# Where a fused decoder block selects experts for its first tiles, and beside which gathers the next group's front runs

## The edit

The stages top, pick and index of group 0 for heads 1 to 7 are made for one tile at a time: tile 0's stand over u units 0 to 22, and tile 1's over u units 20 to 46, where one stage for both tiles stood over the first 22 units. The EARLY stages of group 1 stand over u units 14 to 52 (before 2 to 28), its 12 query and keys stages over 52 to 57 and its selection over 57 to 78 (before, all of LATE over 28 to 76). For group 2, EARLY stands over 57 to 92 (before 44 to 92), query and keys over 92 to 108, and selection over 108 to 140 (before, all of LATE over 92 to 140). Group 3 keeps EARLY over 108 to 156; its query and keys stand over 156 to 172, its selection over 172 to 204. The order of the u and v units is written more briefly and stays the same. The diff, cut to its core:

```diff
@@ -76,9 +76,8 @@
 QN = 4
 NU = SLOTS // QN
 LAG = 3
-EARLY_AHEAD = 84
-LATE_AHEAD = 36
-LATE_INTO = 12
+
+FRONT_AT = {1: (14, 52, 57, 78), 2: (57, 92, 108, 140)}
 
 
 DENSE = ()
@@ -90,25 +89,26 @@
 DENSE_FROM = 211
 
 
+def selection(t):
+
+    return [(k, t, h) for h in range(1, PH) for k in ("top", "pick", "index")] + [("turnidx", t, 0)]
+
+
+def index_stage(g, t, h):
+
+    return ("index", t if g == 0 and h else None, h)
+
+
 def program():
 
 
     total = TILES * NU
-    timed = [(a, 0, ("u", a // NU, a % NU)) for a in range(total)]
-    first = [t for t in ROWED if t < 6]
-    count = len(first) * NU
-    for k in range(count):
-        if not DENSE:
-            tau = NU + LAG + k
-        elif k < count - 16:
-            tau = NU + LAG + (192 - NU - LAG) * k / (count - 16)
-        else:
-            tau = 192 + 2 * (k - count + 16)
-        timed.append((tau + 0.5, 1, ("v", first[k // NU], k % NU)))
-    for k in range(2 * NU):
-        timed.append((7 * NU + LAG + k + 0.5, 1, ("v", 6 + k // NU, k % NU)))
-    timed.sort()
-    units = [u for _, _, u in timed]
+    units = []
+    for a in range(total + NU + LAG):
+        if a < total:
+            units.append(("u", a // NU, a % NU))
+        if a >= NU + LAG:
+            units.append(("v", (a - NU - LAG) // NU, (a - NU - LAG) % NU))
     at = {u: p for p, u in enumerate(units)}
     front = {}
 
@@ -124,11 +124,14 @@
         for a in range(first, end):
             front.setdefault(at[("u", a // NU, a % NU)], []).extend(stages[cut[a - first]:cut[a - first + 1]])
     spread([("front", 0, s) for s in LATE[:12]], 0, 1)
-    spread([("front", 0, s) for s in LATE[12:]], 0, 22)
+    for t, first, end in ((0, 0, 22), (1, 20, 46)):
+        spread_units([("front", 0, s) for s in selection(t)], first, end)
     for g in range(1, GROUPS):
         u0 = 2 * g * NU
-        spread_units([("front", g, s) for s in EARLY], max(2, u0 - EARLY_AHEAD), u0 - LATE_AHEAD)
-        spread_units([("front", g, s) for s in LATE], u0 - LATE_AHEAD, u0 + LATE_INTO)
+        e0, l0, k0, l1 = FRONT_AT.get(g, (u0 - 84, u0 - 36, u0 - 20, u0 + 12))
+        spread_units([("front", g, s) for s in EARLY], e0, l0)
+        spread_units([("front", g, s) for s in LATE[:12]], l0, k0)
+        spread_units([("front", g, s) for s in LATE[12:]], k0, l1)
     out = [("front", 0, s) for s in EARLY] + [("load", 0, 0)]
     before = {t: at[("v", t, 0)] - 2 for t in ROWED}
     for p, (kind, tile, i) in enumerate(units):
...
                 if kind == "u" and slot % TOPK == 0:
-                    pool.wait_ge(dve_made, dve_count(g, ("index", None, slot // TOPK), "index"))
+                    pool.wait_ge(dve_made, dve_count(g, index_stage(g, t, slot // TOPK), "index"))
...
                 elif kind == "pick":
                     act.wait_ge(dve_made, dve_count(g, stage, "picks"))
-                    act.activation(expg[:], expg[:], ACT.Exp).then_inc(act_made, 1)
+                    some = slice(0, GT) if t is None else slice(t, t + 1)
+                    act.activation(expg[:, some], expg[:, some], ACT.Exp).then_inc(act_made, 1)
...
                 elif kind == "top":
-
+                    tiles = range(GT) if t is None else (t,)
                     dve.wait_ge(act_made, act_count(g, ("keys", None, n), "scores"))
                     dve.sem_inc(passed, 1)
                     sixteen_largest([(scores[:, tt, 2 * n + half], top_v[:, tt, half], top_i[:, tt, half])
-                                        for tt in range(GT) for half in range(2)])
+                                        for tt in tiles for half in range(2)])
                     dve.sem_inc(dve_made, 1)
                 elif kind == "pick":
-
-                    for tt in range(GT):
+                    tiles = range(GT) if t is None else (t,)
+                    some = slice(tiles[0], tiles[-1] + 1)
+                    for tt in tiles:
                         ins = dve.tensor_tensor(cands[:, tt, n].rearrange("p (a b) -> p a b", a=TOPK),
                                                 top_v[:, tt, 0].unsqueeze(2).to_broadcast([P, TOPK, TOPK]),
                                                 top_v[:, tt, 1].unsqueeze(1).to_broadcast([P, TOPK, TOPK]), ALU.add)
                     ins.then_inc(dve_step, 1)
                     dve.wait_ge(dve_step, next_step())
                     dve.sem_inc(passed, 1)
-                    sixteen_largest([(cands[:, tt, n], pick_v[:, tt], pick_i[:, tt]) for tt in range(GT)])
-                    dve.tensor_tensor(expg[:], pick_v[:], pick_v[:, :, 0:1].to_broadcast([P, GT, TOPK]),
+                    sixteen_largest([(cands[:, tt, n], pick_v[:, tt], pick_i[:, tt]) for tt in tiles])
+                    dve.tensor_tensor(expg[:, some], pick_v[:, some], pick_v[:, some, 0:1].to_broadcast([P, len(tiles), TOPK]),
                                              ALU.subtract).then_inc(dve_step, 1)
                     dve.wait_ge(dve_step, next_step())
                     dve.sem_inc(dve_made, 1)
                 elif kind == "index":
-
-                    both = GT * TOPK
+                    tiles = range(GT) if t is None else (t,)
+                    some, nt = slice(tiles[0], tiles[-1] + 1), len(tiles)
                     slots = slice(n * TOPK, (n + 1) * TOPK)
-                    ring = slice((g % 2) * GT, (g % 2) * GT + GT)
-                    dve.tensor_scalar(part[:, :, 0], pick_i[:], 4, None, ALU.logical_shift_right)
-                    dve.tensor_scalar(part[:, :, 1], pick_i[:], 15, None, ALU.bitwise_and)
-                    dve.tensor_copy(top_if[:], top_i[:]).then_inc(dve_step, 1)
+                    ring = slice((g % 2) * GT + tiles[0], (g % 2) * GT + tiles[-1] + 1)
+                    dve.tensor_scalar(part[:, some, 0], pick_i[:, some], 4, None, ALU.logical_shift_right)
+                    dve.tensor_scalar(part[:, some, 1], pick_i[:, some], 15, None, ALU.bitwise_and)
+                    dve.tensor_copy(top_if[:, some], top_i[:, some]).then_inc(dve_step, 1)
                     dve.wait_ge(dve_step, next_step())
 
...
```

More of the change, by code:

```diff
@@ L701, in front @@
                 elif kind == "turnidx":
-                    pe.wait_ge(dve_made, dve_count(g, ("index", None, PH - 1), "index"))
+                    pe.wait_ge(dve_made, dve_count(g, index_stage(g, t, PH - 1), "index"))
                     bank, free = bank_of(g, stage)
@@ L866, in front @@
                     if n == 0 and g:
-                        act.wait_ge(dve_made, dve_count(g - 1, ("index", None, PH - 1), "index"))
+                        act.wait_ge(dve_made, dve_count(g - 1, index_stage(g - 1, GT - 1, PH - 1), "index"))
                     drain_to(g, stage, 0, scores[:, :, 2 * n:2 * n + 2, :],
@@ L1210, in front @@
                 elif kind == "index":
-                    both = GT * TOPK
+                    tiles = range(GT) if t is None else (t,)
+                    some, nt = slice(tiles[0], tiles[-1] + 1), len(tiles)
                     slots = slice(n * TOPK, (n + 1) * TOPK)
-                    ring = slice((g % 2) * GT, (g % 2) * GT + GT)
-                    dve.tensor_scalar(part[:, :, 0], pick_i[:], 4, None, ALU.logical_shift_right)
-                    dve.tensor_scalar(part[:, :, 1], pick_i[:], 15, None, ALU.bitwise_and)
-                    dve.tensor_copy(top_if[:], top_i[:]).then_inc(dve_step, 1)
+                    ring = slice((g % 2) * GT + tiles[0], (g % 2) * GT + tiles[-1] + 1)
+                    dve.tensor_scalar(part[:, some, 0], pick_i[:, some], 4, None, ALU.logical_shift_right)
+                    dve.tensor_scalar(part[:, some, 1], pick_i[:, some], 15, None, ALU.bitwise_and)
+                    dve.tensor_copy(top_if[:, some], top_i[:, some]).then_inc(dve_step, 1)
                     dve.wait_ge(dve_step, next_step())
                     if n:
-                        hot = cands[:, :, n - 1:n + 1].rearrange("p t h c -> p t (h c)")
+                        hot = cands[:, some, n - 1:n + 1].rearrange("p t h c -> p t (h c)")
                     else:
@@ L1225, in front @@
                     dve.tensor_tensor(
-                        hot_s, part[:, :, :, :].rearrange("p t w s -> p t (w s)").unsqueeze(3).to_broadcast(
-                            [P, GT, 2 * TOPK, TOPK]),
+                        hot_s, part[:, some].rearrange("p t w s -> p t (w s)").unsqueeze(3).to_broadcast(
+                            [P, nt, 2 * TOPK, TOPK]),
                         const[:, C_IOTA:C_IOTA + 16].unsqueeze(1).unsqueeze(1).to_broadcast(
-                            [P, GT, 2 * TOPK, TOPK]), ALU.is_equal).then_inc(dve_step, 1)
+                            [P, nt, 2 * TOPK, TOPK]), ALU.is_equal).then_inc(dve_step, 1)
                     dve.wait_ge(dve_step, next_step())
-                    for tt in range(GT):
-                        hot_w = hot[:, tt].rearrange("p (w s j) -> p w s j", w=2, j=TOPK)
+                    for tt in tiles:
```

(17 more changed lines are left out.)

## The program it belongs to

```python
def peer_ffn(hn, w_query, sub_keys_1, sub_keys_2, expert_u, expert_v):
    ...
    q = (hf @ w_query).reshape(T, PEER_HEADS, 2, PEER_HALF)
    s1 = jnp.einsum('thc,kc->thk', q[:, :, 0], sub_keys_1, preferred_element_type=F32)
    s2 = jnp.einsum('thc,kc->thk', q[:, :, 1], sub_keys_2, preferred_element_type=F32)
    v1, i1 = lax.top_k(s1, PEER_TOPK)
    v2, i2 = lax.top_k(s2, PEER_TOPK)
    ...
    top_score, pick = lax.top_k(cand_score, PEER_TOPK)
    expert_index = jnp.take_along_axis(cand_index, pick, axis=-1)
    gate = jax.nn.softmax(top_score, axis=-1)
    ...
        u = expert_u[ib]
        a = jnp.einsum('td,thkd->thk', xb, u, preferred_element_type=F32)
        coef = gb * jax.nn.gelu(a, approximate=False)
        vv = expert_v[ib]
        return jnp.einsum('thk,thkd->td', coef.astype(vv.dtype), vv)
```

## Baseline

| What | Before |
|---|---|
| Median time | 3596.61 us |
| Profiled execution: time, span | 3596.75 us, 3594.4 us |
| TensorE busy | 2225.6 us (62%) |
| VectorE busy | 1991.6 us (55%) |
| GpSimd busy | 1954.5 us (54%) |
| ScalarE busy | 351.2 us (10%) |
| Moved by DMA | 1279.01 MB, mean 356 GB/s |
| Bytes of the gathers' queue | 1075.19 MB |
| Chain that ended last | TensorE 31%, DMA 30%, GpSimd 15%, VectorE 14% |

### Profiler output for the unedited kernel

The page is one execution under the profiler, slowest core; times in us unless marked ns, Lnnn a source line. Parts: engine busy times, 40 slices in busy tenths (PEclk is TensorE's granted clock), DMA queues, the critical chain, the costliest instruction groups (busy, mean ns, idle before and its releaser), DMA issues.

```text
span 3594.4 us, 27569 instructions
## 1 busy us (share of the span) xinstructions
PE 2225.6 (62%) x8762; PEld 982.4 (27%) x8762; DVE 1991.6 (55%) x4736; ACT 351.2 (10%) x756; POOL 1954.5 (54%) x2064
## 2 busy tenths in 40 slices
PE   7998777956676687555676687555433333333354
PEld 4545534433232232222332332232100000000011
DVE  2213787665687864454587764454788644444300
ACT  1211122110101210000011210000001000000000
POOL 0001222236556565566656665567777777777775
PEclk9999987987788798767788898876655655555678
DMA  4244765779999999999999999999999999999998
GB/s 164 94 144 170 288 230 200 270 300 407 395 386 397 359 405 405 408 407 409 393 382 405 357 405 405 408 407 410 409 405 404 405 407 405 410 407 409 407 410 347
DMA packets 390047, 1279.01 MB, mean 356 GB/s; under 512 B 35280, under 2 KB 40400, under 8 KB 389904
## 3 DMA queue, kind: packets, MB, share of 16 engines
q0 software_dynamic: 295376, 1075.19, 75.9%
q1 hardware_dynamic: 88912, 181.61, 13.9%
q10 hardware_dynamic: 5616, 20.45, 1.4%
HBM read 1264.53 MB, written 12.58 MB: 355 GB/s over the span
## 4 chain that ended last, share of the span: by engine, by line
PE 31%; DMA 30%; POOL 15%; DVE 14%; issue 8%; ACT 1%; DVEq 0%; POOLq 0%; ACTq 0%; SPq 0%
DMA rows<-in_peer_v,indexT 23%; PE work L520 16%; POOL rows L506 15%; PE vsum L721 9%; DMA rows<-in_peer_u,index_of 7%; DVE rows L1275 5%; PE work L685 3%; PE work L514 1%; DVE arena L950 1%; DVE top_i L948 0%; DVE top_i L954 0%; DVE arena L1088 0%; ACT arena L759 0%; PE work L697 0%; DVE pick_i L948 0%
## 5 line engine op out<-in xcount | busy, mean ns | idle before, releaser
L1275 DVE CUSTOM_DVE_ANT_0 rows<-rows,hn_now 128x1024 f32<-128x1024 f32 x1024 | 1225.0, 1219 | 818.7 <-DMA rows<-in_peer_u,index_of 789.0
L506 POOL DMA_INDIRECT rows<-in_peer_u,index_of x1024 | 972.3, 950 | 1291.4 <-PE vsum L721 409.1
L721 PE MATMUL vsum<-rows,zcoef 128*32 128x512 f32 x4096 | 774.1, 894 | 1035.9 <-DMA rows<-in_peer_v,indexT 1034.4
L506 POOL DMA_INDIRECT rows<-in_peer_v,indexT x1024 | 976.0, 953 | 327.7 <-issue 292.0
L520 PE MATMUL work<-arena 128*128 128x512 f32 (+1 forms) x2176 | 964.4, 600 | 47.4 <-DVEq L1072 18.3
L721 PEld LDWEIGHTS vsum<-rows,zcoef 128*32 128x32 f32 x4096 | 153.9, 141 | 1557.1 <-issue 1552.2
L520 PEld LDWEIGHTS work<-arena 128*128 128x128 f32 x2176 | 419.2, 197 | 580.6 <-issue 549.5
L759 ACT ACTIVATE arena<-work 128x512 f32<-128x512 f32 (+1 forms) x256 | 150.3, 587 | 1469.6 <-PE work L520 515.6
L685 PE MATMUL work<-arena 128*128 128x256 f32 x1024 | 245.8, 401 | 9.7 <-issue 8.9
L685 PEld LDWEIGHTS work<-arena 128*128 128x128 f32 x1024 | 205.3, 204 | 66.9 <-issue 36.4
L514 PE MATMUL work<-const,arena 128*128 128x128 f32 x488 | 89.8, 346 | 204.0 <-DVE arena L1097 64.3
(11 more groups left out here) (137 smaller groups left out, 1207.2 us busy)
## 6 DMA issues: line engine op xcount, KB each, us to landing
arena<-in_w_in SPq DMA_DIRECT2D x44, 2048.0 KB, 13.0
arena<-in_peer_w_query SPq DMA_DIRECT2D x16, 2048.0 KB, 19.7
arena<-in_w_ret_branch SPq DMA_DIRECT2D x8, 2048.0 KB, 15.2
arena<-in_w_out SPq DMA_DIRECT2D x8, 2048.0 KB, 16.0
rows<-in_peer_u,index_of POOLq DMA_INDIRECT x1024, 9.0
rows<-in_peer_v,indexT POOLq DMA_INDIRECT x1024, 9.2
arena<-in_x SPq DMA_DIRECT2D x16, 512.0 KB, 19.7
arena<-in_w_att_branch SPq DMA_DIRECT2D x4, 2048.0 KB, 12.0
```

Source lines behind the costliest of these rows:

```text
L506: pool.indirect_dma_start(rows[:, n % RING], None, table, bass.IndirectOffsetOnAxis(ap=places, axis=0),).then_inc(row_landed[n % RING], 16)
L721: last = pe.matmul(vsum[half][32 * j:32 * j + 32, :], zcoef[:, j, i % 8], rows[:, n % RING, half * CW:(half + 1) * CW], start=(i == 0), st ...
L1275: dve.tensor_tensor_reduce(out=rows[:, n % RING], in0=rows[:, n % RING], in1=hn_now[:], scale=1.0, scalar=0.0, op0=ALU.mult, op1=ALU.add, ...
```

## A guess before measuring

Gathers were taken to bound the kernel from about 800 us, with transfers idling from 400 to 800 us behind VectorE. 93 us gained less 30 given back, about 60 us, gave 3535 us, range 3485 to 3580.

## Measured

The edit cost 0.77% of the run time.

The changed kernel takes 3625.8 us (median of four runs, 3618.74 to 3626.66), the kernel before 3596.76 us beside it. The ratio is 1.0077 with a 95% interval of 1.006 to 1.0095: 29 us slower. The profiled execution took 3625.37 us.

The account below looks back on a forecast made before the run.

Parts of the forecast that it names:

- What bounds the kernel: Gathers bound it from about 800 us; from 400 to 800 us some 150 us of transfer idle, GpSimd waiting 248 us.
- The first 14 u units done about 90 us after 400 us: Ahead of group 1's EARLY, 14 u units run with tile 0's selection only, about 90 us after 400 us.
- 79 units done by 960 us, a gain of 93 us: By about 960 us 79 units done instead of about 61: 18 units at 5.2 us, 93 us gained.
- The stretch that was put at 400 us: Group 1's EARLY beside 38 u and 17 v units: near TensorE's limit, about 400 us, holding 55 units instead of 26.
- the query and keys stages behind it: Five pairs of units with group 1's query and keys, behind its EARLY: about 70 us.
- All later transfers shift earlier by that, less 30 us for the squeezed front of group 2: After about 960 us all transfers keep the 93 us lead, less 30 us given back: about 60 us faster.
- The squeezed front: Group 2's EARLY in 35 pairs, not 48: some 450 us, TensorE near 90% busy, transfers waiting an estimated 30 us.
- The strongest way to the other side: Group 2's packed EARLY and group 1's query and keys make TensorE's queue the limit: 600 us, not 450; 3640 us; slower 0.05.
- Selection by tile: Small selection instructions double in number, perhaps 10 us of VectorE, partly hidden.

## Review

### Why the prediction was wrong

**The measured outcome and its cause.** The prediction was 3535 us, 60 us faster; the kernel took 3625.8 us, 29 us slower. The main cause is that the change packs two pieces of work too tightly beside the gathers after u unit 57: group 2's EARLY stages (from both mixers to the first two heads' keys) into 35 pairs of a u and a v unit (four gathers each) instead of 48, and group 1's selection of experts into 21 units instead of about 31. With both spread out again (EARLY over units 57 to 105, the selection over 57 to 88, group 3's front moved along), and all else as changed, the kernel took 3581.2 us, 45 us less and 16 us faster than the kernel before. Room for the fronts of groups 2 and 3 alone gave 3596.45 us (29 us back), and the wider selection alone 3606.68 us (19 us back). What this does in the machine: from 1000 to 1500 us the DMA rate is 354 GB/s instead of 392, and GpSimd waits 178 us instead of 118 for TensorE's v sums to release row buffers, while TensorE waits 3 us instead of 75 for rows. TensorE's other idle time, inside the stages of the fronts, is 113 us instead of 63, and the v sums (TensorE's sums over the rows that the v units fetch) stand behind these stages in its list. With both pieces spread out these four figures were 388 GB/s, 114.5 us, 61 us and 71 us.

**What bounds the kernel: right.** The prediction said that transfers bound the kernel from about 800 us on, and that between 400 and 800 us they idle because GpSimd waits for buffers that VectorE has yet to read. In the changed kernel that wait (370 to 800 us) fell from 248 to 186 us, and the rate from 400 to 800 us rose from 252 to 277 GB/s.

**The first 14 u units done about 90 us after 400 us: right.** Group 1's first stage, which stands at unit 14, started on TensorE at 494 us.

**79 units done by 960 us, a gain of 93 us: wrong, and this is the step that failed first.** By 960 us the changed kernel had issued 280 gathers, 70 units, against the 247 of the kernel before, so it was 8 units ahead and not 18; at 1000 us it was 9.5. The stretch that was put at 400 us, group 1's EARLY beside 55 units "near TensorE's limit", took about 450 (494 to 946 us), and the query and keys stages behind it 86 instead of 70, to 1032 us. And the step counted gathers where it had to count bytes of all queues: at 1000 us the gathers were 20.3 MB ahead, the weights 9.8 MB behind. The true lead was 10.5 MB, 26 us at 400 GB/s. That is the term mis-sized by 67 us.

**All later transfers shift earlier by that, less 30 us for the squeezed front of group 2: wrong by a missing term.** After 1000 us the changed kernel lost 56 us of bytes, from 26 us ahead to 30 us behind. The squeezed front was named, and its 30 us were about right: giving room back returned 29 us, though that run moved group 3's front as well, and the squeeze put alone into the kernel before cost 19 us. What was left out is that the change also packs group 1's selection, nearly all of it VectorE work, into 21 units; before, it stood beside group 2's EARLY too, but over 31. Spreading that alone returned 19 us. By the sum of busy time neither shows: TensorE was 77% busy, VectorE 64% in that stretch; group 2's EARLY, foreseen at 450 us and near 90% busy, took 502 us, from 1045 to 1547 us. With these terms the sum would have been 26 gained, 29 and 19 lost and some 8 more after 1500 us, which makes 30 us slower. It is made after the fact: the 29 and the 19 are what two runs gave back, and both together gave back 45 and not 48.

**The strongest way to the other side: the right mechanism in one of its two parts.** It said that the packed EARLY of group 2 and the five pairs with group 1's query and keys make TensorE's in-order queue the limit, so that v sums free no buffers. The first happened. The second didn't: while those query matmuls ran, the DMA rate was 404 to 407 GB/s. Its time, 3640 us, doesn't follow from its own terms (93 us of lead less 150 us give about 3654 us), so that it lies near the measured 3625.8 us is partly luck. It was given a chance of 5%, too little for a path whose price the prediction had itself put at a third of the expected gain.

**Selection by tile** was held to cost little. With the change's fronts it is even worth about 10 us (3636.1 us in a single run with both tiles selected at once over the first 22 units). But put alone into the kernel before, with the two tiles' selections over 12 units each beside group 1's EARLY, it cost 25 us, all before 1000 us, and the kernel took 3621.85 us. What made it dear there was not separated.

**TensorE's idle start** (103 us, from 391 to 494 us, before group 1's first stage) was not named in the prediction. Beginning group 1's EARLY at unit 2 gave 3614.39 us, 11 us back, and with room for groups 2 and 3 as well 3589.4 us. It is a second, smaller term, not the cause.

What stays open: how much of the 19 us of the packed selection passes through VectorE's list and how much through ScalarE's, which waits for each pick stage in turn; and where the 8 us go that are lost from 1500 to 2300 us (393 GB/s against 397). The changed kernel loses them although group 3's EARLY stands where it stood; with the squeeze put alone into the kernel before they aren't lost (397).

### What to carry to other kernels

When stages of one pipeline are moved beside the transfers of another, keep a ledger in bytes over all queues, stretch by stretch: a lead in gathers can be a debt in weights, and a lead counts only if every later stretch keeps the old rate. Then check the density, in stages per unit, of everything that the move pushes together, not only of the piece that moved: engines that are 64 to 77% busy held the transfers up here, since each works its list in order. The Trainium skill says that where the most-contended engine changes over time, performance may be improved by interleaving the regimes (Perfetto Trace Analysis, section Optimization Strategy). The runs here bear out the "may": group 1's front, begun later beside more gathers, made 3625.8 us with what follows it packed and 3581.2 us with it spread, against 3597 us before.

### What the runs showed of the hardware

While TensorE of the changed kernel had nothing to do, its granted clock was at the lower level (1.2 of 2.4 GHz); from 370 to 400 us it was 0.88 on the mean. From 400 to 503 us only eight small matmuls ran:

```profile
400.00:503.00 103.00, 1.97 (x8) 1.57 (x8) 91.30 (x242) 5.96 (x12) 51.65 (x56) 0.50 0.82 293
```

The first 23 projection matmuls after it, from 508.8 us, took 11.69 us, 508 ns each, where 16 take 7.13 us (446 ns each) later on. So the slow restart cost them 1.4 us, and of the 11 us that an earlier start of group 1's front gave back the clock can explain only a small part; that the rest is work put off is the likely reading, not shown by itself. Also unexpected was how flat the DMA rate is once nothing holds it: 402 to 410 GB/s in nearly every stretch of 100 or 200 us after 2400 us, in the kernel before and in the changed one, nearly all of it gathers of 4 KB rows.
